# Moving the chunk outputs of a gated recurrence behind the sample products, and the norm into one tile

## What was changed

The numbers of the tiles behind which the pieces are put become: sample products 54 to 61 (55 to 62 before), sample outputs 56 to 63 (57 to 64), chunk outputs two heads behind each of the tiles 62 to 65 (one head behind each of 53 to 60), in three banks in turn (one bank before), spatial gating 66 to 69 (64 to 67), the norm sums of all eight heads behind tile 70 (four behind each of 68 and 69), the split of the two branch outputs at tile 76 (74). ScalarE's copy of a sample product comes after the weight cast of its tile instead of before it. The sums of the router's weights are put one step earlier.

```diff
--- before.py
+++ after.py
@@ -373,10 +373,9 @@
         LEVEL_AT = [I0 + 4, V0 + 1, V0 + 5, V0 + 10, V0 + 15, V0 + 18, V0 + 21, V0 + 24]
         KFIN_AT, STATE_AT = GA0 + 2, GA0 + 4
         SAMPLE_AT = STATE_AT + 1
-        PROD_AT = SAMPLE_AT + 2
-        OUT_AT = PROD_AT + 2
-        assert PROD_AT + H <= GB0
-        SGU_AT = OUT_AT + H - 1
+        O_AT = SAMPLE_AT + H + 1
+        assert O_AT + 1 < GB0
+        SGU_AT = O_AT + 4
         NORM_AT = SGU_AT + 4
         SUMS_AT = 8
         Y_AT = NORM_AT + 6
@@ -693,21 +692,22 @@
                                 mm = pe.matmul(psum[4 + r][:, P * j:P * (j + 1)], ktm[:, tt, P * h:P * h + P], itm[:, tt, P * h:P * h + P],
                                                start=(tt == 0), stop=(tt == 1))
                     mm.then_inc(st_mm, 1)
-                if SAMPLE_AT <= n < SAMPLE_AT + H:
-                    h = n - SAMPLE_AT
-                    b = psum[4]
-                    if h:
-                        pe.wait_ge(o_ev, h)
-                    else:
-                        pe.wait_ge(st_ev, 1)
-                    pe.matmul(b[:, 0:P], itm[:, 0, P * h:P * h + P], sc[:, h, 0, :], start=True, stop=True)
-                    pe.matmul(b[:, P:2 * P], itm[:, 0, P * h:P * h + P], scx[:, h, :], start=True, stop=False)
-                    pe.matmul(b[:, P:2 * P], itm[:, 1, P * h:P * h + P], sc[:, h, 1, :], start=False, stop=True).then_inc(o_mm, 1)
-                if PROD_AT <= n < PROD_AT + H:
-                    sample_products(n - PROD_AT)
-                if OUT_AT <= n < OUT_AT + H:
-                    sample_out(n - OUT_AT)
-                if n == SGU_AT + 1:
+                if SAMPLE_AT < n <= SAMPLE_AT + H:
+                    sample_products(n - SAMPLE_AT - 1)
+                if SAMPLE_AT + 3 <= n < SAMPLE_AT + 3 + H:
+                    sample_out(n - SAMPLE_AT - 3)
+                if O_AT <= n < O_AT + 4:
+                    for h in (2 * (n - O_AT), 2 * (n - O_AT) + 1):
+                        b = psum[(4, 5, 7)[h % 3]]
+                        if h >= 3:
+                            pe.wait_ge(o_ev, h - 2)
+                        else:
+                            pe.wait_ge(st_ev, 1)
+                            pe.wait_ge(s_qe, 7 if h < 2 else 8)
+                        pe.matmul(b[:, 0:P], itm[:, 0, P * h:P * h + P], sc[:, h, 0, :], start=True, stop=True)
+                        pe.matmul(b[:, P:2 * P], itm[:, 0, P * h:P * h + P], scx[:, h, :], start=True, stop=False)
+                        pe.matmul(b[:, P:2 * P], itm[:, 1, P * h:P * h + P], sc[:, h, 1, :], start=False, stop=True).then_inc(o_mm, 1)
+                if n == SGU_AT:
 
                     pe.wait_ge(v_ln, 3)
                     pe.wait_ge(o_ev, 9)
@@ -720,16 +720,14 @@
                         if g >= 3:
                             pe.wait_ge(sgu_ev, g - 2)
                         else:
-                            pe.wait_ge(o_ev, 8)
-                            pe.wait_ge(s_qe, 8)
-                            pe.wait_ge(v_ln, 3)
+                            pe.wait_ge(o_ev, 9)
                         if g == 0:
                             pe.wait_ge(ws_ready, 1)
                         for tt in range(2):
                             mm = pe.matmul(b[:, P * tt:P * tt + P], vtm[:, tt, P * g:P * g + P], wsm[:, g, :], start=True, stop=True)
                         mm.then_inc(sgu_mm, 1)
-                if NORM_AT <= n < NORM_AT + 2:
-                    for h in range(4 * (n - NORM_AT), 4 * (n - NORM_AT) + 4):
+                if n == NORM_AT:
+                    for h in range(H):
                         b = psum[4 + h % 4]
                         if h >= 4:
                             pe.wait_ge(n_std, h - 3)
@@ -793,7 +791,7 @@
                     cols = slice(P * f, P * f + P)
                     gemm_tile(N_IN + 2 * r + f, [hi[:, k, cols] for k in range(H)], [lo[:, k, cols] for k in range(H)],
                               y_parts[:, br, 0, :, :], y_parts[:, br, 1, :, :])
-                if r == SUMS_AT + 1:
+                if r == SUMS_AT:
 
                     pe.wait_ge(rw_ready, 1)
                     for a, w in enumerate((rwg, rwb)):
@@ -1105,12 +1103,6 @@
                         act.wait_ge(s_out[0], 32)
                         act.wait_ge(s_out[1], 32)
                     act.activation(dest[name][:, j, :], src, func[name]).then_inc(act_evac, 1)
-                if PROD_AT < n <= PROD_AT + H:
-                    h = n - PROD_AT - 1
-                    act.wait_ge(s_q, h + 1)
-                    if h:
-                        act.wait_ge(s_o, h)
-                    act.copy(outer, psum[5 + 2 * (h % 2)][:, 0:2 * P]).then_inc(s_qe, 1)
                 if n + 3 >= FIRST + 2:
                     hi_part(n + 3)
                 if n == 1:
@@ -1133,11 +1125,17 @@
                         m = P if tt < 2 else NS
                         act.wait_ge(v_ln_var, tt + 1)
                         act.activation(mv[0:m, tt, 2:3], mv[0:m, tt, 1:2], ACT.Sqrt, bias=eps[0:m, :]).then_inc(v_std, 1)
-                if n == SGU_AT + 2:
+                if SAMPLE_AT + 2 <= n < SAMPLE_AT + 2 + H:
+                    h = n - SAMPLE_AT - 2
+                    act.wait_ge(s_q, h + 1)
+                    if h:
+                        act.wait_ge(s_o, h)
+                    act.copy(outer, psum[5 + 2 * (h % 2)][:, 0:2 * P]).then_inc(s_qe, 1)
+                if n == O_AT + 5:
                     act.wait_ge(o_ev, 9)
                     act.activation(osq[:, :, :], qf[:, :, :], ACT.Square).then_inc(o_sq, 1)
-                if NORM_AT <= n < NORM_AT + 2:
-                    for h in range(4 * (n - NORM_AT), 4 * (n - NORM_AT) + 4):
+                if n == NORM_AT:
+                    for h in range(H):
                         act.wait_ge(n_mm, h + 1)
                         act.activation(ostd[:, h, :], psum[4 + h % 4][:, 0:T], ACT.Sqrt, bias=eps, scale=1.0 / P).then_inc(n_std, 1)
                 if n == Y_AT:
@@ -1358,16 +1356,17 @@
                 a = h % 4
                 dve.wait_ge(s0_in[a], 16 * (h // 4 + 1))
                 link(dve.tensor_tensor(s0b[a], s0b[a], fqk[:, 0, h, :].unsqueeze(2).broadcast_to([P, NS, P]), ALU.mult))
-                dve.wait_ge(o_mm, h + 1)
-                dve.tensor_copy(qf[:, h, 0:NP_], psum[4][:, 0:NP_]).then_inc(o_ev, 1)
-                lo_to(PROD_AT + h + 1)
+                lo_to(SAMPLE_AT + h + 2)
                 dve.wait_ge(vb_in[h % 2], 16 * (h // 2 + 1))
                 for b in range(NS):
                     ins = dve.scalar_tensor_tensor(out=s0b[a][:, b, :], in0=vb[h % 2][:, b, :], scalar=fqk[:, 2, h, b:b + 1], in1=s0b[a][:, b, :],
                                                    op0=ALU.mult, op1=ALU.add)
                 ins.then_inc(s_new, 1)
 
-            lo_to(OUT_AT + H + 1)
+            for h in range(H):
+                lo_to(O_AT + h // 2 + 2)
+                dve.wait_ge(o_mm, h + 1)
+                dve.tensor_copy(qf[:, h, 0:NP_], psum[(4, 5, 7)[h % 3]][:, 0:NP_]).then_inc(o_ev, 1)
             dve.wait_ge(s_o, 8)
             dve.tensor_copy(qf[:, :, NP_:T], psum[6][:, 0:H * NS].rearrange("p (h b) -> p h b", b=NS)).then_inc(o_ev, 1)
```

## The program it belongs to

```python
proj = jnp.einsum('btd,dc->btc', x, w_in)          # 80 tiles of 128 columns
u_pre, v_pre, q_pre, f_pre, i_pre, g_pre, gate_a, gate_b = jnp.split(proj, ...)
y_a, v_rows = chunk_spatial_gating(u_pre, v_pre, sgu_ln_g, sgu_ln_b, w_s, b_s)
# HGRN2, 8 heads, state 128 x 128 per head:
o = scores @ v + (q * exp(g)) @ S                   # prompt: chunk outputs
S_new = f * S + k (x) v                             # samples: one step of the state
o_sample = q @ S_new
o = o * rsqrt(mean(o * o) + eps) * norm_g * silu(g) # the norm
merged = sigmoid(gate_a) * (y_a @ w_out_a) + sigmoid(gate_b) * (y_b @ w_out_b)
x = LN(ALPHA * x + merged @ w_o)
x = LN(ALPHA * x + MoE(x))                          # 16 experts, their weights read from HBM
```

## The kernel as it stood

| what | value |
|---|---|
| time, median of 3 runs | 1694.34 us (1693.29 to 1695.16) |
| profiled execution | 1694.34 us, span 1692.6 us |
| granted TensorE clock, mean | 0.992 |
| TensorE matmul busy | 1595.0 us (94%) |
| VectorE busy | 686.4 us (41%) |
| ScalarE busy | 386.5 us (23%) |
| chain that ended last | TensorE 84%, DMA 11%, VectorE 3%, ScalarE 1% |

### Its profile

One profiled execution on the slowest core, in us unless ns is written; L12 is line 12 of the kernel. 1 busy time (PEld: TensorE's weight loads), 2 busy tenths in 40 slices (PEclk: granted clock), 3 DMA queues, 4 the chain that ended last, 5 costly groups with the idle time before them and its releaser, 6 DMA issues.

```text
span 1692.6 us, 23705 instructions
## 1 busy us (share of the span) xinstructions
PE 1595.0 (94%) x10374; PEld 1075.0 (64%) x10374; DVE 686.4 (41%) x991; ACT 386.5 (23%) x398; POOL 43.1 (3%) x79
## 2 busy tenths in 40 slices
PE   8999999999999999999999998998998988988995
PEld 8999999999999999983433432433334324324432
DVE  6547678648585565545510110300201101202706
ACT  5454555523354332330000000000000000000000
POOL 2000000012000000000000000000000000000000
PEclk9999999999999999999999999999999999999998
DMA  8675566579656759979999999999999999999996
GB/s 241 185 224 151 150 177 172 150 196 330 195 163 179 234 182 307 277 277 375 423 389 430 427 428 428 429 429 428 429 427 429 428 429 429 429 428 429 427 416 226
DMA packets 252719, 545.86 MB, mean 322 GB/s; under 512 B 6080, under 2 KB 219152, under 8 KB 228320
## 3 DMA queue, kind: packets, MB, share of 16 engines
q1 hardware_dynamic: 245888, 527.06, 82.6%
q0 software_dynamic: 4640, 15.47, 2.9%
q10 hardware_dynamic: 2112, 2.16, 0.4%
HBM read 537.73 MB, written 6.95 MB: 322 GB/s over the span
## 4 chain that ended last, share of the span: by engine, by line
PE 84%; DMA 11%; DVE 3%; ACT 1%; issue 1%; DVEq 0%; POOL 0%; ACTq 0%
PE bank L892 18%; PE bank L957 13%; PE bank L608 12%; PE bank L609 12%; PE bank L610 12%; DMA ring_high<-wu 9%; PE bank L867 5%; PE bank L1013 3%; PE bank L651 2%; DMA ring_high<-wd 1%; PE bank L947 1%; ACT xt L1187 1%; DMA reg_uv<-x_t 1%; DVE reg_pk L1550 0%; PE bank L1007 0%
## 5 line engine op out<-in xcount | busy, mean ns | idle before, releaser
L610 PE MATMUL bank<-x_hi,w_lo 128*128 128x264 f32 x1216 | 344.3, 283 | 0.0
L608 PE MATMUL bank<-x_hi,w_hi 128*128 128x264 f32 x1200 | 343.4, 286 | 0.4 <-DVE w_lo L1228 0.4
L609 PE MATMUL bank<-x_lo,w_hi 128*128 128x264 f32 x1200 | 340.0, 283 | 0.0
L1228 DVE TENSOR_TENSOR w_lo<-ring_low,w_hi 128x2048 fp32r<-128x2048 f32 x107 | 244.8, 2288 | 154.3 <-ACT w_hi L1060 153.9
L892 PE MATMUL bank<-ring_low,reg_pk 128*64 128x512 f32 x1008 | 224.8, 595 | 22.4 <-DMA ring_low<-wu 18.6
L1060 ACT CAST w_hi<-ring_low 128x2048 fp32r<-128x2048 f32 x107 | 203.6, 1903 | 143.1 <-PE bank L610 91.2
L892 PE MATMUL bank<-ring_high,reg_pk 128*64 128x512 f32 x1024 | 225.3, 593 | 7.3 <-DMA ring_high<-wu 6.6
L610 PEld LDWEIGHTS bank<-x_hi,w_lo 128*128 128x128 f32 x1216 | 228.0, 187 | 0.0
L608 PEld LDWEIGHTS bank<-x_hi,w_hi 128*128 128x128 f32 x1200 | 226.1, 188 | 1.6 <-issue 0.8
L609 PEld LDWEIGHTS bank<-x_lo,w_hi 128*128 128x128 f32 x1200 | 226.2, 189 | 0.1
L892 PEld LDWEIGHTS bank<-ring_low,reg_pk 128*64 128x64 f32 x1008 | 69.6, 137 | 172.3 <-issue 132.2
(11 more groups left out here) (339 smaller groups left out, 1769.1 us busy)
## 6 DMA issues: line engine op xcount, KB each, us to landing
ring_low<-w_in SPq DMA_DIRECT2D x76, 1024.0 KB, 5.8
ring_high<-wg SPq DMA_DIRECT2D x34, 2048.0 KB, 24.0
ring_low<-wu SPq DMA_DIRECT2D x33, 2048.0 KB, 26.7
ring_high<-wd SPq DMA_DIRECT2D x32, 2048.0 KB, 27.3
ring_low<-wd SPq DMA_DIRECT2D x31, 2048.0 KB, 18.5
ring_low<-wg SPq DMA_DIRECT2D x30, 2048.0 KB, 33.6
ring_high<-wu SPq DMA_DIRECT2D x30, 2048.0 KB, 24.1
ring_low<-wo SPq DMA_DIRECT2D x16, 1024.0 KB, 6.9
```

What stands on the lines that cost most here:

```text
L608: pe.matmul(out, hi[k], of_hi[:, k, :], start=(k == 0), stop=False)
L609: pe.matmul(out, hi[k], of_lo[:, k, :], start=False, stop=False)
L610: mm = pe.matmul(out, lo[k], of_hi[:, k, :], start=False, stop=(k == kk - 1))
L1228: dve.tensor_tensor(lo_of(q), raw_of(q), hi_of(q).bitcast(F32), ALU.subtract).then_inc(lo_ready, 1)
```

## Timing with the edit

Change in run time: +0.68%.

| | time, median | range | runs |
|---|---|---|---|
| before | 1694.09 us | 1693.29 to 1695.16 | 4 |
| after | 1706.8 us | 1705.02 to 1708.11 | 4 |

The change makes the kernel 12.7 us slower, a ratio of 1.0068 with a 95% interval of 1.0051 to 1.0086. The profiled execution of after took 1705.88 us (span 1704.1 us, 11.5 us longer than before).

The account below looks back on a forecast made before the run. TensorE was taken to bound the kernel where the change acts. 1694.3 us plus 2.9 (first new state) plus 2.2 (norm) gave 1699.4 us; predicted 1699.3 us, between 1696.6 and 1701.6.

Parts of the forecast that it names:

- TensorE's work therefore cancels, and only new waits count: On TensorE, the change adds and removes no work, only moves it, so only new waits add time.
- later heads have margin: Sample products after the first: VectorE's 5.7 us a head fit into a tile, so no wait was counted.
- The wait for the first new state: At the first sample product, TensorE waits about 3.6 us for VectorE's new state block; counted as a 2.9 us loss.
- The norm: At the norm sums, the last four heads need banks that ScalarE's roots free late; another 2.2 us.
- Nothing later gives it back: Behind the norm, no later stretch recovers the loss, so both waits count in full.

## Afterwards

### Why the prediction was wrong

The prediction was 1699.3 us, slower by 5; measured was 1706.8 us, slower by 12.7 us (1.0068, interval 1.0051 to 1.0086). The direction held and the size did not.

**The main cause.** The larger part of the loss, some 7.7 us, comes from taking the chunk outputs out of a phase that the transfers hold. While the sample states go in and out, the DMA engines are busy at a share of 1.0 to 1.1 from 370 to 425 us (in stretches of 10 us, the last of 5), before and after. Before, the chunk outputs of the eight heads (0.66 us each, 5.3 us) filled time of TensorE in this phase that transfers would have left empty; behind it, in tiles 62 to 65, nothing hides them. With every other placement undone and only the chunk outputs still moved, the kernel took 1700.9 us, 7.7 us more than the 1693.2 us of the kernel before. In its trace TensorE finished the sample phase no earlier, though it had these 5.3 us less to do in it, and took 5.4 us longer from there to the router. With six 512 KB loads of value rows left out of the phase as well (six heads then reuse the rows of two others), it took 1692.6 us against 1693.8, while the kernel before with the same loads left out stayed at 1694.1 us. So the place cost 7.7 us with the full transfers and nothing with 3 MB less of them.

**The step that failed: "TensorE's work therefore cancels, and only new waits count", with the later heads put at nothing.** As bookkeeping it holds: up to the router the trace has 11.6 us of waits and 1.7 us of lower clock, 0.4 us of waits before, and the way there grew by 12.9 us. But it took the moved work as costing the same in both places and looked for new waits at two places only, which left out what bounds each stretch. The same 5.3 us were free in one place and paid in the other. The claim beside it, that later heads have margin because VectorE's 5.7 us fit into a tile, counted VectorE's work and not the weights and states it waits for. With the tiles shortened, ScalarE's waits for weights in the phase went from 14.8 to 27.1 us, and part of them reached TensorE.

**The wait for the first new state, forecast as 3.6 us.** It came, 3.7 us. The sum took it as 2.9 us, where 3.6 less the half microsecond of before is 3.1. Its clock was left out: behind the wait the granted clock was 0.89 and 0.77 for 5 us each, and the products started 0.22 us apart instead of 0.12, the lower of the two levels (1.2 and 2.4 GHz), for another 1.7 us. The Trainium skill, "TensorE: Matmul & The Clock Gate", Part 1, says that the clock is gated down when the array has been idle and that activity releases it. The spacing of 0.22 and then 0.12 us behind this wait agrees. But this wait was no separate term: with the whole chain moved one tile later it disappeared, and the time stayed at 1706.5 us. In its place TensorE waited 1.8 us for a weight remainder, still 3.3 us for copies, and had the lower clock behind the copies and in the norm instead.

**The copies behind the cast.** The forecast has no term for this change of order. In the trace of the changed kernel TensorE waited 3.7 us in all for such copies, the longest behind a cast for which ScalarE had waited 7.18 us for weights. With the copy ahead of the cast again these waits were gone and the time was 1705.3 us, 12.1 us above the kernel before: 1.6 us of other waits, for VectorE's states, took their place, and in the profiled execution a lower clock in the norm cost another 1.7 us.

**The norm, forecast as 2.2 us.** Right: the burst of all eight norm sums waited 2.28 us for ScalarE.

**The router sums, not in the forecast.** They were put one step earlier, and TensorE waited 1.9 us for VectorE's scaled router weights. VectorE was no later than before (its wait for a cast ahead of them was 5.72 us, and 5.82 us before); the request was earlier. The norm and the sums were plain losses: with both put back and the rest of the change kept, the kernel took 1701.0 us, 7.8 us above the kernel before instead of 12.7.

**Nothing later gives it back.** Right for the waits: those behind the router are the same before and after. The router starts 13.3 us later, and the span is 11.5 us longer; most of the difference is 1.7 us of lower clock that the profiled execution of before had behind the router and that of after had not.

How waiting and lower clock share in the 7.7 us is known from one execution only: with only the chunk outputs moved it had 2.8 and 1.7 us of waits and, between 410 and 430 us, lost 3.4 us to the lower clock. The two were not separated by an experiment.

### What to carry to other kernels

Before moving work of the busiest engine, ask for both places what the stretch is paced by: work that fills a stretch held by transfers can be free there and cost its full time elsewhere, as here, though no wait shows this before the move. If taking away one wait leaves the time as it is, look at the clock behind the waits that stay, and for one limit under all of them, here the DMA share above 1.0, and test that limit by taking load off it, with the same relief given to the kernel before as a control.

### What the hardware showed beyond expectation

A wait of 2.28 us in the norm was followed by full clock in one kernel (the next eight products took 2.05 us) and by a lower one in two others (3.70 us for the same eight with the copy ahead of the cast, 3.46 us with the chain one tile later); the wait was the same to 0.01 us. Times of the changed kernel go with the mean granted clock: of 23 executions the four at 0.991 or more took 1701.9 to 1705.0 us, the three at 0.987 or less 1708.1 to 1713.0 us.

In the sample phase of the kernel before a full share moved 293 to 350 GB/s, in the expert stage 429 GB/s. The packets of the phase average 988 bytes (19.75 MB in 19,996 between 365 and 430 us), those of the expert stage some 14,600 (168.89 MB in 11,598 between 800 and 1200 us). The Trainium skill, "Perfetto Trace Analysis", DMA Optimizations, says that DMAs under 2 KB have a significant overhead per transfer. Taken for packets, these two rates agree with it, but no run here changed the packet size alone.
